# A ring that holds two kinds of weight chunks, and three pieces of late work moved behind the expert rows: one change to an eight-core encoder block

## The chip, the cores and the metric

The kernel runs on the eight cores of one Trainium2 chip. Each core owns 32 of the 256 tokens for everything that is per token, computes what all tokens need (keys, values, forget gates) for itself, and reads nearly all weights of the block from HBM. There is no exchange between the cores. The metric is the device time of the slowest core, in microseconds (us); lower is better.

## The reference

The block is one layer of a conditioned encoder, followed by a norm. Weights are float32.

```python
ada = silu(c) @ w_ada + b_ada          # shift1, scale1, gate1, shift2, scale2, gate2
h = rmsnorm(x) * (1 + scale1) + shift1
da_q, da_k, da_v, hg_q, hg_ff, hg_fb, hg_i, hg_g, g_a, g_b = split(h @ w_in)
y = sigmoid(g_a) * (diff_attention(q, k, v) @ w_branch_attn) \
  + sigmoid(g_b) * (hgrn2(q, f_fwd, f_bwd, i, g) @ w_branch_hgrn)
x = x + gate1 * (y @ w_out)
h2 = rmsnorm(x) * (1 + scale2) + shift2
# PEER: 8 heads, 128 x 128 keys; per token and head the best 16 of 256 candidates
s1, s2 = qp[:, :, 0] @ keys1, qp[:, :, 1] @ keys2
e, sc = best 16 experts and their scores
a = gelu(h2 . u[e]) * softmax(sc)
x = x + gate2 * sum_k a_k * v[e_k]
out = rmsnorm(x)
```

A core's 32 tokens times 8 heads times 16 experts are 4096 expert rows. Each expert row is 2048 numbers of u beside 2048 of v, 16 KB. They are gathered by 32 indirect transfers ("pairs" in the code), each of which brings one row to each of the 128 partitions, 2 MB.

## The kernel before, in words

**The ring.** All weights go through one ring in SBUF: 10 places of 8 KB per partition, filled two at a time, so there are 5 double places of 2 MB. A list `loads`, built ahead by `stream` calls, is the order of the loads; SP issues them one after the other (L364), each as soon as the two chunks that lay in its double place five loads earlier are used up (`used_up`, L331). A load writes 16 KB to each partition, read as one run of 16 KB from HBM.

**The stages.** First 16 loads of `w_ada` for scale1 and shift1. Then ten "units" (the list `ALL`): each works on 512 columns of a projection that all tokens need ("all-token chunks": 4 chunks, method `all_tokens`, L691, on two tiles of 128 tokens or, for the last two units, on one) and on 512 columns of one that only the core's own 32 tokens need ("own chunks": 4 chunks, `own_chunk`, L705). Between the loads of a unit lie further loads of `w_ada`, which VectorE (DVE) sums up (`ada_chunk`, L1098 to L1104). After the units come own-token projections only: `w_gb`, `w_bra`, `w_brb`, `w_out`, `w_query`. The last of these feeds the expert choice. The last columns of gate2 are computed apart: four "gate blocks" of 64 columns for each of four groups, 2 MB each (`w_gate`), which TensorE multiplies in `gate_half` (L998, L1002). The first of the four (`EARLY` = 1) comes through the ring as its last load; the other three come after the pairs.

**A unit before.** A load holds two all-token chunks or two own chunks. `unit(u, *between)` runs both all-token chunks of a load, then a small piece of other TensorE work (`between[0]`, ...), then both own chunks, then another piece, and the same again.

**The pairs.** POOL issues the indirect transfers (L431) into 6 places: one of its own (`rows`) and the 5 double places of the ring, in the order in which the ring's last loads leave them (`slot_of`). Pair n + 6 is issued when TensorE has used pair n (`v_used`). DVE multiplies the u half with h2 (L1428, "dot"), ACT applies gelu to two dots at a time (L666), DVE makes the weights `fa` of the two (L1419, L1422), and TensorE sums the v half (L1058). `route(b)` on DVE finds the experts of 4 heads (16 pairs); `route(0)` ends with the numbers of pairs 0 to 15, `route(1)` with those of pairs 16 to 31. `gates(b)` normalises the softmax whose exponentials ACT makes in `choice_exps(b)`.

**Between the query projection and the pairs.** Before the change, DVE runs `route(0)`, `gates(0)`, `route(1)`, `gates(1)` and only then the first dot. TensorE runs `early_gates()` ahead of the first pair: the spread of the final norm's gains (L1012), the sums of the first half of gate2 over partitions (L1016, L1018) and the first gate block. All waits of the order in which an engine works are written out by hand; no scheduler moves anything.

**The end.** `residual` (L1441 to L1445) adds the experts' sum times gate2 to x in three pieces (6, 1 and 1 of the 8 column blocks), the last after the last gate block; then the norm's root, the scaling and the store.

## Time and profile before

| what | us |
|---|---|
| time, median of 3 runs | 975.16 (971.61 to 976.07) |
| the profiled execution: its time | 975.27 |
| its span on the slowest core (core 4) | 973.6 |
| spans of the eight cores | 964.5 to 973.6 |

| engine, core 4 | busy us | share of the span |
|---|---|---|
| PE (TensorE matmul) | 637.1 | 65% |
| DVE (VectorE) | 284.5 | 29% |
| ACT (ScalarE) | 105.6 | 11% |
| POOL (GpSimd) | 56.9 | 6% |
| the 16 DMA engines, mean | | 90% or more in 39 of 40 slices |

A core moves 322.78 MB at a mean of 332 GB/s. The SP queue (q1) brings 246.70 MB of it, POOL's queue (q0, indirect transfers and gate blocks) 73.40 MB. The share in such a table is a mean over the span. What work is worth is decided in the stage where it lies, by what ends last there.

### The profile page before, as it was taken

To read this page: it belongs to the slowest core of one execution; us is meant where nothing else is said; L and a number is where in the kernel's file an instruction comes from. 1 tells how busy PE (TensorE), PEld (TensorE's weight loads), DVE (VectorE), ACT (ScalarE), POOL (GpSimd) and SP (SyncE) were. 2 spreads that over 40 slices of the span, in tenths; PEclk is the share of its full clock that TensorE was granted. 3 is DMA by queue.
4 is the path that set the end of the run, shared out by engine and by line. 5 is a ranking of instruction groups with operands and counts; after the bars stand their busy time and mean duration, and the time that the engine had idled before them with its cause. 6 is when DMAs were issued, how large, how long until landed. Compare 5 with 4: busy or idle time off the path is not lost.

```text
span 973.6 us, 7533 instructions; the slowest of 8 cores (964.5 to 973.6 us)
## 1 busy us (share of the span) xinstructions
PE 637.1 (65%) x3188; PEld 258.0 (27%) x3188; DVE 284.5 (29%) x391; ACT 105.6 (11%) x192; POOL 56.9 (6%) x60
## 2 busy tenths in 40 slices
PE   1574579678978797779778897674677522222226
PEld 0031133223433333334333263231233200000004
DVE  1002042354244316342440220000203634343432
ACT  0110020001110001001022332100112100000001
POOL 2000000000000000000000000000002122222210
PEclk9787588889979798889879989767567555555556
DMA  9999999999999999999999999999999999999994
GB/s 279 338 335 334 337 342 326 335 337 337 331 341 329 342 341 332 336 342 341 329 339 339 339 341 337 340 337 342 335 340 332 351 323 343 342 343 342 340 336 157
DMA packets 22940, 322.78 MB, mean 332 GB/s; under 512 B 2549, under 2 KB 2678, under 8 KB 2810
## 3 DMA queue, kind: packets, MB, share of 16 engines
q1 hardware_dynamic: 17144, 246.70, 75.1%
q0 software_dynamic: 5472, 73.40, 22.0%
q10 hardware_dynamic: 290, 2.20, 0.8%
q8 instruction: 25, 0.41, 0.2%
q14 instruction: 9, 0.07, 0.0%
HBM read 322.03 MB, written 0.26 MB: 331 GB/s over the span
## 4 chain that ended last, share of the span: by engine, by line
DMA 68%; PE 25%; DVE 4%; issue 1%; ACT 1%; SPq 0%; POOL 0%; DVEq 0%
DMA ring<-uv_dram,eidx 15%; DMA ring<-w_ada_dram 14%; PE ps L691 12%; DMA ring<-w_query_dram 6%; DMA ring<-w_k_dram 5%; DMA ring<-w_i_dram 5%; DMA ring<-w_gb_dram 5%; PE ps L705 4%; DMA ring<-w_brb_dram 3%; DMA ring<-w_out_dram 3%; DMA ring<-w_maj_dram 3%; DMA ring<-w_min_dram 3%; DMA ring<-w_half_dram 3%; DMA ring<-w_v_dram 2%; PE ps L1058 2%; DVE acc L1104 2%
## 5 line engine op out<-in xcount | busy, mean ns | idle before, releaser
L691 PE MATMUL ps<-ring,hT 128*128 128x512 f32 x576 | 284.3, 656 | 79.5 <-DMA ring<-w_i_dram 18.4
L691 PEld LDWEIGHTS ps<-ring,hT 128*128 128x128 f32 x576 | 119.9, 212 | 238.7 <-issue 150.6
L1104 DVE SCALAR_TENSOR_TENSOR acc<-ring,cs,acc 128x2048 f32<-128x2048 f32 x45 | 105.8, 2351 | 130.0 <-DMA ring<-w_ada_dram 127.0
L1058 PE MATMUL ps<-ring,fa 128*32 128x512 f32 x208 | 47.1, 1042 | 86.7 <-DVE fa L1422 86.7
L1428 DVE CUSTOM_DVE_ANT_0 ring<-ring,h2rep 128x2048 f32<-128x2048 f32 x26 | 59.7, 2295 | 88.1 <-DMA ring<-uv_dram,eidx 88.1
L753 PE MATMUL ps<-ring,csb 128*32 128x512 f32 x256 | 50.9, 939 | 46.6 <-DMA ring<-w_ada_dram 46.5
L705 PE MATMUL ps<-ring,hT 128*32 128x512 f32 x448 | 58.9, 653 | 9.3 <-DMA ring<-w_gb_dram 9.3
L431 POOL DMA_INDIRECT ring<-uv_dram,eidx x26 | 39.7, 1528 | 103.1 <-PE ps L1058 78.2
L721 PEld LDWEIGHTS ps<-consts,ps_sb 128*128 128x128 f32 x224 | 33.9, 231 | 27.6 <-issue 27.5
L1058 PEld LDWEIGHTS ps<-ring,fa 128*32 128x32 f32 x208 | 8.3, 161 | 123.8 <-DVE fa L1422 103.4
L1058 PE MATMUL ps<-rows,fa 128*32 128x512 f32 x48 | 10.9, 1001 | 45.3 <-DVE fa L1422 44.5
L705 PE MATMUL ps<-ring,yT 128*32 128x512 f32 x128 | 25.6, 941 | 20.3 <-DMA ring<-w_out_dram 20.3
L721 PE MATMUL ps<-consts,ps_sb 128*128 128x32 f32 x224 | 36.6, 313 | 1.9 <-ACT qpT L639 0.9
L481 ACT ACTIVATE ps_sb<-ps 128x512 f32<-128x512 f32 x28 | 16.7, 597 | 142.9 <-PE ps L705 142.9
L753 PEld LDWEIGHTS ps<-ring,csb 128*32 128x32 f32 x256 | 8.9, 142 | 85.2 <-DMA ring<-w_ada_dram 61.4
L705 PE MATMUL ps<-ring,h2T 128*32 128x512 f32 x128 | 21.8, 820 | 12.6 <-DMA ring<-w_query_dram 10.3
L410 POOL TENSOR_SCALAR oml<-lb 128x2048 f32<-128x2048 f32 x1 | 1.9, 1902 | 433.0 <-ACT lb L562 433.0
L705 PEld LDWEIGHTS ps<-ring,hT 128*32 128x32 f32 x448 | 13.2, 116 | 43.1 <-issue 31.7
L666 ACT ACTIVATE gel<-dots 128x2 f32<-128x2 f32 x16 | 3.3, 204 | 187.7 <-DVE dots L1428 187.7
L1428 DVE CUSTOM_DVE_ANT_0 rows<-rows,h2rep 128x2048 f32<-128x2048 f32 x6 | 13.8, 2292 | 16.8 <-DMA rows<-uv_dram,eidx 16.8
L705 PE MATMUL ps<-ring,obT 128*32 128x512 f32 x64 | 13.1, 960 | 7.1 <-DMA ring<-w_brb_dram 4.6
L1098 DVE SCALAR_TENSOR_TENSOR acc<-ring,cs,acc 128x1024 f32<-128x1024 f32 x7 | 9.0, 1285 | 22.8 <-DMA ring<-w_half_dram 22.3
(271 smaller groups left out, 382.8 us busy)
## 6 DMA issues: line engine op xcount, KB each, us to landing
ring<-w_ada_dram SPq DMA_DIRECT2D x40, 2048.0 KB, 25.3
ring<-w_ga_dram SPq DMA_DIRECT2D x8, 2048.0 KB, 21.4
ring<-w_gb_dram SPq DMA_DIRECT2D x8, 2048.0 KB, 23.2
ring<-w_out_dram SPq DMA_DIRECT2D x8, 2048.0 KB, 29.7
ring<-w_query_dram SPq DMA_DIRECT2D x8, 2048.0 KB, 27.2
ring<-w_k_dram SPq DMA_DIRECT2D x4, 2048.0 KB, 26.4
ring<-w_q_dram SPq DMA_DIRECT2D x4, 2048.0 KB, 21.5
ring<-w_v_dram SPq DMA_DIRECT2D x4, 2048.0 KB, 24.8
```

The costliest lines, as they stand in the source:

```text
L410: pool.tensor_scalar(oml[:, :, :], lb[:, :, :], -1.0, 1.0, ALU.mult, ALU.add).then_inc(S("oml_ready"), 1)
L431: pool.indirect_dma_start(out=slots[slot_of[pair % N_SLOTS]], out_offset=None, in_=a["uv"], in_offset=bass.IndirectOffsetOnAxis(ap=eidx[:, ...
L481: act.activation(dst, ps[2 + i % 2][:, :], ACT.Copy).then_inc(S("own_read"), 1)
L666: act.activation(gel[:, GROUP * g:GROUP * g + GROUP], dots[:, GROUP * g:GROUP * g + GROUP], ACT.Gelu)\
L691: mm = pe.matmul(ps[t][:, :], hT[:, 4 * j + k, P * t:P * t + P], ring[:, c % RING, k, :], start=(j == 0 and k == 0), stop=(j == 3 and k == 3))
L705: mm = pe.matmul(ps[2 + i % 2][OWN * k:OWN * k + OWN, :], lhs[:, 4 * j + k, 0:OWN], ring[:, c % RING, k, :], start=(j == 0), stop=(j == la ...
L721: mm = pe.matmul(folded[:, OWN * n:OWN * n + OWN], src[:, P * n:P * n + P], fold, start=True, stop=True)
L753: mm = pe.matmul(ps[4 + s][OWN * g:OWN * g + OWN, :], csb[:, k, :], ring[:, c % RING, g, :], start=(k == 0), stop=(k == KT - 1), tile_posi ...
L1058: mm = pe.matmul(ps[2][OWN * g:OWN * g + OWN, :], fa[:, (pair // GROUP) % 2, pair % GROUP, :], rows_of(pair, 1)[:, W * g:W * g + W], start ...
L1098: step("in_order", dve.scalar_tensor_tensor(d, w[:, 0:D // 2], cs[:, 2 * k:2 * k + 1], d, ALU.mult, ALU.add))
L1104: ins = dve.scalar_tensor_tensor(d, w, cs[:, k:k + 1], d, ALU.mult, ALU.add)
L1428: dve.tensor_tensor_reduce(rows, rows, h2rep[:, :], 1.0, 0.0, ALU.mult, ALU.add, dots[:, pair_n:pair_n + 1])\
```

## The change

Three things change; the bytes that a core reads stay the same, and so do the sizes of all matmuls.

1. In the units, a load now holds one all-token chunk beside one own chunk, in a new array `w_units` that each core is given in that order, again one run of 16 KB to a partition. The order of work in a unit becomes: one all-token chunk, a piece of other work, one own chunk, four times. The loads of `w_ada` stay at the same counts between them.
2. The first gate block leaves the ring. POOL loads it after the pairs, like the other three, in two halves of 1 MB (runs of 8 KB).
3. `route(1)` and `gates(1)` move on DVE behind the work on pairs 0 to 3; ACT's `choice_exps(1)` moves with them. The spread and the half gate sums move on TensorE ahead of pair 8 (`SPREAD_AT`), and their matmuls are put in another order: first all four with `sel`, then all four with `ones`.

```diff
-BLOCKS, FIRST, EARLY = 8, 4, 1
+BLOCKS, FIRST = 8, 4
+SPREAD_AT = TOPK // 2
@@
         for u, (name, n, tiles) in enumerate(ALL):
-            for j in range(4 // PER):
-                all_at[u] += stream("pe_used", a[name][n, j])
-                stream_ada(PER * (tiles - 1))
-                own_at[u] += stream("pe_used", a[own_names[u][0]][own_names[u][1], j])
-                if j * PER % 4 == 0 or u % 2 or j == 2:
+            for j in range(4):
+                all_part, own_part = stream("pe_used", a["w_units"][u, j])
+                all_at[u].append(all_part)
+                own_at[u].append(own_part)
+                if j < 3 or u % 2:
                     stream_ada(PER * (tiles - 1))
@@
-        for b in range(EARLY):
-            for m in range(0, HALVES, PER):
-                gate_at += stream("pe_used", a["w_gate"][b][:, m:m + PER, :, :])
@@ POOL
-            for b in range(EARLY, BLOCKS - FIRST):
-                n = PAIRS + b - EARLY
+            for b in range(BLOCKS - FIRST):
+                n = PAIRS + b
@@ ACT
-            choice_exps(1)
-            act.wait_ge(S("fg_spread"), 1)
-            act.activation(fgq[:, :], ps[6][:, :], ACT.Copy).then_inc(S("fg_kept"), 1)
             for g in range(groups):
+                if g == 2:
+                    choice_exps(1)
+                if g == SPREAD_AT // GROUP + 1:
+                    act.wait_ge(S("fg_spread"), 1)
+                    act.activation(fgq[:, :], ps[6][:, :], ACT.Copy).then_inc(S("fg_kept"), 1)
@@ PE, a unit
-                for j in range(0, 4, PER):
-                    for m in range(PER):
-                        all_tokens(u, j + m)
+                for j in range(4):
+                    all_tokens(u, j)
                     if j < len(between):
                         between[j]()
-                    for m in range(PER):
-                        own_chunk(u, j + m, hT)
-                    for later in between[j + 1:j + PER]:
-                        later()
+                    own_chunk(u, j, hT)
@@ PE, the pairs
-            early_gates()
+            pe.wait_ge(S("h2rep_ready"), 4)
             pe.wait_ge(S("own_read"), N_OWN)
             for pair in range(PAIRS):
+                if pair == SPREAD_AT:
+                    spread_and_half()
@@ DVE
             route(0)
             gates(0)
-            route(1)
-            gates(1)
             dve.wait_ge(S("h2rep_ready"), 4)
@@
             for pair_n in range(PAIRS):
+                if pair_n == 2 * GROUP:
+                    route(1)
+                    gates(1)
                 gathered(dve, pair_n)
```

**The loads.** SP's queue in unit 2, before: `w_v` is the all-token projection, `w_hq` the own one.

```order
L364 DMA ring<-w_v_dram 128x4096
L364 DMA ring<-w_ada_dram 128x4096
L364 DMA ring<-w_hq_dram 128x4096
L364 DMA ring<-w_ada_dram 128x4096
L364 DMA ring<-w_v_dram 128x4096
L364 DMA ring<-w_ada_dram 128x4096
L364 DMA ring<-w_hq_dram 128x4096
```

And the same unit now:

```order
L358 DMA ring<-w_units_dram 128x4096
L358 DMA ring<-w_ada_dram 128x4096
L358 DMA ring<-w_units_dram 128x4096
L358 DMA ring<-w_ada_dram 128x4096
L358 DMA ring<-w_units_dram 128x4096
L358 DMA ring<-w_ada_dram 128x4096
L358 DMA ring<-w_units_dram 128x4096 x2
```

The last row runs over into unit 3. The number and the places of the `w_ada` loads are the same; each of the other loads has changed its content.

**TensorE in a unit.** Here is unit 2 before; `hT` is the normalised input, the rows that don't read `ring` are the pieces in between.

```order
L691 MATMUL ps<-ring,hT 128x512 x16
L801 MATMUL ps<-consts,k_tok 128x128 x12
L705 MATMUL ps<-ring,hT 32x512 x8
L721 MATMUL ps<-consts,qpart 128x32 x4
L801 MATMUL ps<-consts,k_tok 128x128 x4
L732 MATMUL ps<-acc,ones 32x512 x4
L691 MATMUL ps<-ring,hT 128x512 x16
L721 MATMUL ps<-consts,qpart 128x32 x4
L705 MATMUL ps<-ring,hT 32x512 x8
L743 MATMUL ps<-consts,crow 128x4 x4
```

Now:

```order
L687 MATMUL ps<-ring,hT 128x512 x8
L797 MATMUL ps<-consts,k_tok 128x128 x12
L701 MATMUL ps<-ring,hT 32x512 x4
L687 MATMUL ps<-ring,hT 128x512 x8
L717 MATMUL ps<-consts,qpart 128x32 x4
L797 MATMUL ps<-consts,k_tok 128x128 x4
L728 MATMUL ps<-acc,ones 32x512 x4
L701 MATMUL ps<-ring,hT 32x512 x4
L687 MATMUL ps<-ring,hT 128x512 x8
L717 MATMUL ps<-consts,qpart 128x32 x4
L701 MATMUL ps<-ring,hT 32x512 x4
```

A double place is given back after 8 wide and 4 narrow matmuls, where before it was 16 wide ones or 8 narrow ones.

**TensorE between the last query projection and the pairs.** Before, with `h2T` the normalised input of the experts, `rows_122` the pairs' own place and `csb_90` the conditioning vector spread over columns:

```order
L705 MATMUL ps<-ring,h2T 32x512 x32
L721 MATMUL ps<-consts,ps_sb 128x32 x8
L987 MATMUL ps<-keys,qpT 32x128 x8
L1012 MATMUL ps<-quarter,sel 128x512
...
L1016 MATMUL ps<-quarter,sel 32x256
L1018 MATMUL ps<-acc,ones 32x256
L998 MATMUL ps<-quarter,sel 32x64 x4
L1002 MATMUL ps<-ring,csb_90 32x64 x64
L1058 MATMUL ps<-rows_122,fa 32x512 x4
L1058 MATMUL ps<-ring,fa 32x512 x20
```

Now:

```order
L701 MATMUL ps<-ring,h2T 32x512 x32
L717 MATMUL ps<-consts,ps_sb 128x32 x8
L979 MATMUL ps<-keys,qpT 32x128 x8
L1046 MATMUL ps<-rows_122,fa 32x512 x4
L1046 MATMUL ps<-ring,fa 32x512 x20
L1046 MATMUL ps<-rows_122,fa 32x512 x4
L1046 MATMUL ps<-ring,fa 32x512 x4
L1003 MATMUL ps<-quarter,sel 128x512
L1008 MATMUL ps<-quarter,sel 32x256 x4
L1011 MATMUL ps<-acc,ones 32x256 x4
L1046 MATMUL ps<-ring,fa 32x512 x16
```

The pairs follow the expert scores at once; the spread and the sums stand behind pair 7, and the gate block has gone to the others at the end.

**DVE around the second routing, now.** `gate` is the softmax weight, `dots` the u products; the rows L1347 to L1395 are `route(1)` and `gates(1)`, of which the first and the last stand here. Before, they stood ahead of the first dot.

```order
L1395 TENSOR_SCALAR gate<-cg,rt 128x16
L1417 ISA rows_122,dots<-rows_122,h2rep 128x2048
...
L1405 TENSOR_TENSOR av<-gel,gate 128x2
L1408 TENSOR_TENSOR fa<-consts,av 128x64
L1347 MAX vals<-sc 128x8 x2
...
L1395 TENSOR_SCALAR gate<-cg,rt 128x16
L1417 ISA ring,dots<-ring,h2rep 128x2048
```

Two groups of two pairs are done between the two routings.

## Rows read from the trace of the kernel before

**Rows 1.** The page: DMA share and GB/s in 40 slices, and the bytes.

```profile
DMA  9999999999999999999999999999999999999994
GB/s 279 338 335 334 337 342 326 335 337 337 331 341 329 342 341 332 336 342 341 329 339 339 339 341 337 340 337 342 335 340 332 351 323 343 342 343 342 340 336 157
DMA packets 22940, 322.78 MB, mean 332 GB/s; under 512 B 2549, under 2 KB 2678, under 8 KB 2810
```

**Rows 2.** The chain that ended last, by engine.

```profile
DMA 68%; PE 25%; DVE 4%; issue 1%; ACT 1%; SPq 0%; POOL 0%; DVEq 0%
```

**Rows 3.** Stretches of core 4: length, busy (PE, PEld, DVE, ACT, POOL), PEclk, DMA, GB/s.

```profile
96.00:108.00 12.00, 6.71 (x32) 1.10 (x32) 0.00 (x0) 0.00 (x0) 0.00 (x0) 0.66 1.00 328
115.00:530.00 415.00, 334.55 (x1072) 142.69 (x1073) 150.54 (x120) 44.46 (x83) 1.90 (x1) 0.87 1.00 337
780.00:950.00 170.00, 49.11 (x220) 7.94 (x212) 68.88 (x81) 2.65 (x13) 41.07 (x30) 0.55 1.00 338
```

**Rows 4.** SP's queue, core 4: line waited for: us in total, times, longest us.

```profile
SPq L331 <- PE ps L691: 293.1, 20, 19.3
```

**Rows 5.** The chain of core 4 in unit 0: start us, us, what.

```profile
145.72 16.65 PE ps L691 x32
162.37 1.90 PE ps L705 x16
```

**Rows 6.** The page, DMA issues: count, KB each, median us to landing.

```profile
ring<-w_query_dram SPq DMA_DIRECT2D x8, 2048.0 KB, 27.2
ring<-w_gate_dram SPq DMA_DIRECT2D x1, 2048.0 KB, 35.4
```

**Rows 7.** Timeline, core 4: start us, us, what [idle before <-releaser].

```profile
737.37 1.21 POOL L431 DMA_INDIRECT rows<-uv_dram,eidx  x1 [129.22 <-DVE eidx L1401]
...
744.59 3.64 PE L705 MATMUL ps<-ring,h2T 128*32 128x512 f32 x16 [4.75 <-DMA ring<-w_query_dram]
...
752.62 2.07 PE L1012 MATMUL ps<-quarter,sel 4*128 4x512 f32 x2
...
753.23 0.49 DVE L1359 MAX8 vals<-sc 128x8 f32<-128x128 f32 x2 [12.67 <-ACT sc L641]
...
761.37 0.23 DVE L1407 TENSOR_SCALAR gate<-cg,rt 128x16 f32<-128x16 f32 x1
...
762.54 0.44 PE L998 MATMUL ps<-quarter,sel 4*32 4x64 f32 x8
...
767.01 0.94 POOL L431 DMA_INDIRECT ring<-uv_dram,eidx  x1 [17.04 <-PE ps L1002]
...
769.69 2.37 DVE L1428 CUSTOM_DVE_ANT_0 ring<-ring,h2rep 128x2048 f32<-128x2048 f32 x1 [2.85 <-DMA ring<-uv_dram,eidx]
```

**Rows 8.** Core 5: span and clock, POOL's timeline, a stretch as in rows 3.

```profile
core 5: 973.4 us, clock 0.757
...
772.34 3.05 POOL L431 DMA_INDIRECT ring<-uv_dram,eidx  x1 [18.14 <-PE ps L1002]
...
770.00:780.00 10.00, 5.04 (x104) 2.29 (x100) 6.97 (x10) 0.41 (x2) 5.98 (x3) 0.71 0.89 297
```

**Rows 9.** Core 4, timeline of one group of two pairs, near the end.

```profile
935.23 2.29 DVE L1428 CUSTOM_DVE_ANT_0 ring<-ring,h2rep 128x2048 f32<-128x2048 f32 x1 [3.52 <-DMA ring<-uv_dram,eidx]
...
938.28 3.64 PE L1058 MATMUL ps<-ring,fa 128*32 128x512 f32 x16 [8.80 <-DVE fa L1422]
```

**Rows 10.** Core 4, the end: stretches as in rows 3, then the timeline.

```profile
948.00:960.00 12.00, 7.84 (x221) 4.37 (x222) 4.58 (x9) 2.29 (x4) 0.00 (x0) 0.64 0.87 300
960.00:974.00 14.00, 6.88 (x209) 6.17 (x208) 2.40 (x13) 0.77 (x2) 0.00 (x0) 0.62 0.12 48
...
955.21 2.65 PE L1002 MATMUL ps<-ring,csb 128*32 128x64 f32 x128
...
966.18 2.35 PE L1002 MATMUL ps<-ring,csb 128*32 128x64 f32 x75 [0.90 <-issue]
...
971.02 0.35 SPq L371 DMA_DIRECT2D out_dram<-sqf  x1
```

More of the change, by code:

```diff
@@ L85 @@
        ("w_maj", 0, 2), ("w_maj", 1, 2), ("w_min", 0, 1), ("w_min", 1, 1)]
-UNITS = len(ALL)
+OWN_NAMES = [("w_q", 0), ("w_q", 1), ("w_hq", 0), ("w_hq", 1), ("w_hg", 0), ("w_hg", 1)] + [("w_ga", n) for n in range(4)]
 def layer(nc, a, out):
@@ L297, in layer @@
         stream_ada(2 * KT)
-        own_names = [("w_q", 0), ("w_q", 1), ("w_hq", 0), ("w_hq", 1), ("w_hg", 0), ("w_hg", 1)] \
-            + [("w_ga", n) for n in range(4)]
         for u, (name, n, tiles) in enumerate(ALL):
@@ L1017, in early_gates @@
                               start=True, stop=False, tile_position=(0, OWN * g))
+                for g in range(NG):
                     mm = pe.matmul(ps[1][OWN * g:OWN * g + OWN, at], ones[:, 0:OWN], acc[:, GATE2 % 2, W // 2 * g:W // 2 * g + W // 2],
@@ L1020, in early_gates @@
                 mm.then_inc(S("gate_done"), 1)
-                pe.wait_ge(S("cs_spread"), 1)
-                for b in range(EARLY):
-                    for m in range(HALVES):
-                        c = gate_at[HALVES * b + m]
-                        landed(pe, c)
-                        gate_half(b, m, ring[:, c % RING, :, :].rearrange("p a n -> p (a n)")).then_inc(S("pe_used"), 1)
             for b in range(2):
@@ L1062, in _ @@
             bank7_free(pe, "x2")
-            for b in range(EARLY, BLOCKS - FIRST):
+            for b in range(BLOCKS - FIRST):
                 for m in range(HALVES):
                     pe.wait_ge(S(f"gate_in{b}{m}"), 16)
-                    mm = gate_half(b, m, rows_of(PAIRS + b - EARLY, m))
+                    mm = gate_half(b, m, rows_of(PAIRS + b, m))
                 mm.then_inc(S("gate_done"), 1)
@@ L1477, with unit_places @@
     H = HEADS * P
-    names = ["w_q", "w_k", "w_v", "w_hq", "w_ff", "w_fb", "w_i", "w_hg"]
-    w = {n: slabs(w_in[:, H * i:H * i + H]) for i, n in enumerate(names)}
-    w["w_ga"] = slabs(w_in[:, 8 * H:8 * H + D])
-    w["w_gb"] = slabs(w_in[:, 8 * H + D:])
+    cuts = {n: w_in[:, H * i:H * i + H] for i, n in enumerate(["w_q", "w_k", "w_v", "w_hq", "w_ff", "w_fb", "w_i", "w_hg"])}
+    cuts["w_ga"] = w_in[:, 8 * H:8 * H + D]
+    def unit_places(**scans):
+        part = lambda name, n: {**cuts, **scans}[name][:, W * n:W * n + W].reshape(4, 4, P, W).transpose(0, 2, 1, 3)
+        return whole(np.stack([np.stack([part(name, n), part(*OWN_NAMES[u])], 2) for u, (name, n, _) in enumerate(ALL)]))
+    units = {True: unit_places(w_maj=cuts["w_ff"], w_min=cuts["w_fb"]), False: unit_places(w_maj=cuts["w_fb"], w_min=cuts["w_ff"])}
+    w = {"w_gb": slabs(w_in[:, 8 * H + D:])}
     w["w_bra"] = slabs(x["w_branch_attn"][0])
@@ L1519 @@
             "xT": xT,
-            "w_maj": f_fwd if flipped else f_bwd,
-            "w_min": f_bwd if flipped else f_fwd,
+            "w_units": units[flipped],
         }
```

9 lines of the change are left out of this document (4 added, 5 removed).

## The prediction

> **What bounds the kernel now.** I read the page first. The DMA engines are busy for 90% or more of every slice but the last, and move 322.78 MB at a mean of 332 GB/s [rows 1]. The chain that ended last agrees: 68% of it is DMA and 25% PE [rows 2]. So the question of every edit is whether bytes, rate or idle time of the DMA engines change, and whether the end after the last byte does.
>
> The bytes don't change. Next I read stretches. From 115 to 530 us, the units, the DMA share is 1.00 at 337 GB/s; from 780 to 950 us, the pairs, it is 1.00 at 338 [rows 3]. A busy DMA engine is slower in some stretches (328 GB/s at 96 to 108 us with the same share of 1.00 [rows 3]; single slices between 323 and 351 [rows 1]), with no link to what PE or DVE do there. So a double place of 2.1 MB (2048 KB) costs 2.1 / 0.338 = 6.2 us of DMA time, and only three places have idle DMA engines at all: the start, the passage from ring to pairs, and the end.
>
> **Part 1, the units.** PE works 16.65 us on a load of two all-token chunks and 1.90 us on one of two own chunks [rows 5]: 18.6 us for two loads, while their DMA and that of the two `w_ada` loads between takes 4 x 6.2 = 24.8 us. PE keeps up. What it does is jerky: SP waited 293.1 us in 20 waits for the wide matmuls, 19.3 us at the longest [rows 4]. Five places hold 5 x 6.2 = 31 us of transfers, so a wait of 19.3 us leaves 11.7 us of work queued, and the share of 1.00 says that this was enough. After the change a place comes back after (16.65 + 1.90) / 2 = 9.3 us of PE time. The longest wait falls by about 9 us and the reserve grows by as much, but a reserve that was never used up is worth nothing. Gain: 0. The pieces in between come at most one chunk, 16.65 / 2 = 8.3 us, earlier in PE's order; if one of them then waits for DVE or ACT, PE stands still up to 8.3 us, still inside the reserve. The rate of the new array is not in the trace. 40 loads of 2.1 MB are 83.9 MB, 249 us at 337 GB/s. I take the rate of the same stretch, since runs (16 KB) and loads stay what they were. Bounds: 328 GB/s, the slow stretch, gives 255.8 us, +6.8; 351 GB/s, the best slice, gives 239.0 us, -10. Both hold for 12 to 24 us in the trace, not for 249.
>
> **Part 2, the first gate block.** It is the ring's last load, and 35.4 us under way where the query loads need 27.2 [rows 6], because from 737.37 us on POOL's indirect transfers run beside it [rows 7]. PE comes to it after the spread and the half sums and frees its place so late that POOL, 17.04 us idle, issues pair 5 only at 767.01 us [rows 7]. Does the DMA queue run dry meanwhile? On core 4 hardly: the dot of pair 2 begins at 769.69 [rows 7], so pairs 3 and 4, 12 us of work, lie ahead. On core 5, which is as slow (973.4 us [rows 8]), pair 5 is issued at 772.34 after 18.14 us, and from 770 to 780 us the DMA share falls to 0.89 at 297 GB/s [rows 8]: 10 x 0.11 = 1.1 us of idle engines, on average. The engines that had finished their part of pair 4 had nothing, though others were still at it.
>
> With the block gone, the last query load is the ring's last. Its place is free when PE has used it, 744.59 + 3.64 = 748.2 us [rows 7], so pair 5 is issued at about 749, 18 us earlier than now. Is there a hole ahead of the pairs, since 6.2 us of filling go? No: pair 0 is issued at 737.37, 7 us before the last query load lands, and four further places free themselves by then. Every pair lands 6.2 us earlier: pair 0 at 751, pair 1 at 757, pair 2 at 769.69 - 6.2 = 763.5. The filling comes back at the end as 2 more transfers of 1 MB on POOL's queue. Gain: the hole, 1.1 us on core 5, about 0.3 on core 4; I take 0.7. From below it is bounded by 0 (the engine that ends last may never have been idle in the hole), from above by 1.5.
>
> At the end PE has four blocks instead of three. A block takes 2.65 us [rows 10] and its transfer 6.2, so each is done before the next has landed, and after the last half the same 2.35 us of PE and the same steps to the store at 971.02 follow [rows 10]. Cost: 0.
>
> A rule of the Trainium skill bears on this move. By "DMA: Bandwidth & Descriptors", section "Latency and other measured facts", two of the sixteen DMA engines usually lag, and this is put down to queues filled by software, which is POOL's. The trace shows the spread of the engines: the share is 0.87 from 948 to 960 us and 0.12 from 960 to 974 [rows 10]. By that rule the spread would grow with the software queue's bytes, 73.4 to 75.5 MB, by 3% of it, 0.2 us; by the rows alone 0.
>
> **Part 3, the second routing.** From 753.23 to 761.37 + 0.23 us, 8.4 us, DVE runs `route(1)` and `gates(1)` ahead of the first dot [rows 7]. The first dots gain from the move: pair 1 can be weighed at 757.3 + 2.29 + 0.76 = 760.4 (0.76 is the step from the end of a dot to the PE's start, 938.28 - 937.52 [rows 9]), PE is done with pair 0 at 762 and with pair 1 at 764, and pairs 6 and 7 are issued then; before, PE was still at the gate block until pair 5 could go out at 767.01 [rows 7]. After pair 3 DVE is away for 8.4 us. A group of two pairs lasts 12.4 us, DVE's part of it is at most 2 x 2.29 + 0.76 = 5.3 us [rows 9], so 7.1 are free and the rest, 1.3 us, is late. ACT loads two tables more for the exponentials; it is idle in that time. Pair 16 needs the numbers of `route(1)`, which are there at about 772.5 + 8.4 = 781 us; POOL issues it only when pair 10 is used, and that lands at 751 + 10 x 6.2 = 813.
>
> The spread and the half sums take PE from 752.62 to 762.54, 9.9 us [rows 7]. Behind pair 7 they stand in the gap of a group: PE works 3.64 us and waits 8.80 [rows 9]. 9.9 - 8.8 = 1.1 us late, less if the new order is faster. Both delays reach POOL as issues 1 us late, with 3 or more pairs, 19 us, queued. Cost 0; without that cover 1.3 + 1.1 = 2.4 us. A gain beyond the hole, already counted in part 2, is excluded, since there is no other idle DMA time here.
>
> **Sum.** 0 - 0.7 + 0 + 0 = -0.7 us against the profiled execution's own 975.27, of which 973.6 is span: 974.6. That execution lies 0.1 above the median, so the median to expect is 974.5.
>
> A second rule of the Trainium skill weighs against any larger gain. "HBM Reference", section "Specifications (TRN2)", says that two cores share the bandwidth of their domain. By it, idle time of one core's engines is partly used by its neighbour already, and the gain would be under 0.7; no row here can tell.
>
> **Rivals.**
>
> *A, the new array is read more slowly, and the kernel gets slower.* Mechanism: 83.9 MB come from one array that each core has in its own order, and the DMA rate in the units falls. It decides from 331 GB/s down, where the 249 us become 253.5, +4.5; at 328, +6.8: 975.3 + 6.8 - 0.7 = 981.4. For it: with the share at 1.00 every loss of rate is a loss of time, and the rate does wander at a share of 1.00 [rows 3]. Against it: run, load and order of addresses inside a load stay.
>
> *B, the end is evened out.* Until the last half lands at 966.18 us the engines idle on average for 12 x 0.13 = 1.6 us and 6.2 - 14 x 0.12 = 4.5 us [rows 10], 6.1 in all. If an engine lags because of where the hole and the ring's last load left it, the last byte comes up to 6.1 us earlier: 975.3 - 6.1 = 969.2. For it: the hole and the spread are both signs of the same laggard. Against it: 170 us of pairs lie between, in which places are given out by the slowest engine alone.
>
> *C, the cover of part 3 fails.* The dots come late enough that the queue has gaps at 780 to 800 us: 975.3 + 2.4 = 977.7. For it: on core 5, 12 us queued were not enough. Against it: now there are 19.
>
> *D, nothing.* The hole was never on the path of the last engine: 975.3 in the profiled execution.
>
> *E, the opposite of A.* At 343 GB/s, which single slices reach, the 83.9 MB take 244.6 us, -4.4: 975.3 - 4.4 - 0.7 = 970.2.
>
> **How the numbers follow.** A measurement of this kernel can tell about 0.5%, 4.9 us, from no change. Forecast with D, which differ by less than the runs do: 0.62, all within 0.5%. C: 0.07, within 0.5%. A: 0.11, of which 0.10 is slower by over 0.5%. B: 0.14, of which 0.13 is faster by over 0.5%. E: 0.06, of which 0.05. Faster 0.18, same 0.72, slower 0.10. The range reaches to 969.5, nearly all of B and E, and to 979.0, with C and the beginning of A: under 2 in 10 is left out.
>
> **What would show it.** Right: in the profile after, the DMA share from 115 to 530 us still 1.00 and the rate 336 to 339; SP's longest wait for the wide matmuls near 10 us instead of 19.3; pair 5 issued about 749 us and pair 6 about 762; no slice under 0.97 around 770 to 780 on any core; the second routing near 772 to 781; the last half landing and the store at nearly the same times as now. Wrong: a share of 1.00 at a lower or higher rate in the units (A or its opposite); a share under 0.97 at 780 to 810 (C); the stretch from 948 us to the end shorter by more than 2 us (B).

## The result and the profile after

The changed kernel takes 964.27 us (median of 7 runs, 962.55 to 966.02); the kernel before, run beside it, 975.05 (7 runs, 970.71 to 977.58). The ratio is 0.9891, with a 95% interval of 0.9863 to 0.9920: 10.8 us faster. Forecast were 974.5 us and a range of 969.5 to 979.0. The forecast was wrong, and the result lies outside its range. Executions in which one of the chip's two dies ran over 1% longer than the other at a lower clock are left out of all ratios and of the table by clock below.

The page of after, slowest core (core 4): DMA share and GB/s in 40 slices, bytes, and the chain by engine, to be read against [rows 1, 2].

```profile
DMA  9999999999999999999999999999998999999995
GB/s 273 337 345 336 345 343 344 339 343 345 338 346 341 346 346 341 343 341 346 344 341 344 342 345 342 343 341 346 339 345 281 336 346 344 350 342 351 344 331 200
DMA packets 23084, 322.78 MB, mean 336 GB/s; under 512 B 2565, under 2 KB 2694, under 8 KB 2826
...
DMA 70%; PE 23%; DVE 5%; issue 1%; SPq 0%; ACT 0%; POOL 0%; DVEq 0%; POOLq 0%
```

The bytes are the same; the mean rate is 336 GB/s instead of 332. One slice now stands out, the 31st, with 281 GB/s and a share below 90%. Four stretches of core 4 (columns as in [rows 3]: length, busy us of PE, PEld, DVE, ACT, POOL, granted clock, DMA share, GB/s):

```profile
96.00:108.00 12.00, 6.02 (x36) 1.07 (x32) 0.00 (x0) 0.00 (x0) 0.00 (x0) 0.64 1.01 344
115.00:530.00 415.00, 361.14 (x1104) 146.88 (x1097) 153.06 (x122) 49.59 (x90) 2.06 (x1) 0.87 1.00 343
720.00:730.00 10.00, 7.39 (x80) 3.44 (x77) 5.22 (x20) 3.35 (x6) 3.70 (x4) 1.00 0.63 235
780.00:950.00 170.00, 57.98 (x567) 15.97 (x567) 64.67 (x81) 5.21 (x17) 36.80 (x28) 0.59 0.99 344
```

The units move 343 GB/s instead of 337 at the same share of 1.00, but so do the loads of `w_ada` ahead of them (344 instead of 328) and the pairs behind (344 instead of 338), which no edit touches. A pair of single profiles therefore can't say where the 10.8 us come from. SP's longest wait for a place in the units, from 115 to 530 us, is 13.6 us instead of 19.3 [rows 4] (columns: us in total, times, longest):

```profile
SPq L325 <- PE ps L701: 346.3, 38, 13.6
```

The passage to the pairs, core 4, POOL and DVE, against [rows 7, 8]; everything stands some 12 us earlier:

```profile
725.39 1.21 POOL L425 DMA_INDIRECT rows<-uv_dram,eidx  x1 [129.20 <-DVE eidx L1389]
...
733.66 0.94 POOL L425 DMA_INDIRECT ring<-uv_dram,eidx  x1 [2.08 <-PE ps L701]
748.97 0.94 POOL L425 DMA_INDIRECT rows<-uv_dram,eidx  x1 [14.37 <-PE ps L1046]
...
767.14 0.23 DVE L1395 TENSOR_SCALAR gate<-cg,rt 128x16 f32<-128x16 f32 x1
767.41 2.29 DVE L1417 CUSTOM_DVE_ANT_0 ring<-ring,h2rep 128x2048 f32<-128x2048 f32 x1
```

Pair 5 is issued 8.3 us behind pair 0, and no longer 29.6 (767.01 - 737.37 [rows 7]); the second routing has ended at 767.14 + 0.23 us, and the dot behind it starts at once, so its data were there already and it is late by a little. But ahead of the pairs there is now a hole: from 720 to 730 us the engines are busy for 0.63 of the time (above), 3.7 us idle.

The end, against [rows 10]: the stretches from 935 us, and the store.

```profile
935.00:947.00 12.00, 7.98 (x316) 6.60 (x316) 0.90 (x2) 2.08 (x3) 0.00 (x0) 0.78 0.98 340
947.00:961.00 14.00, 8.03 (x250) 7.11 (x242) 3.40 (x16) 0.77 (x2) 0.00 (x0) 0.62 0.25 102
...
958.68 0.35 SPq L365 DMA_DIRECT2D out_dram<-sqf  x1
```

In the last 26 us the engines idle for 12 x 0.02 + 14 x 0.75 = 10.7 us; before, it was 12 x 0.13 + 14 x 0.88 = 13.9. That looks like rival B, but it is one core of one execution each. As a mean of the eight cores the last 26 us hold 10.3 us of idle before and 10.5 after, so nothing moved there.

### The profile page after: what moved, and what is told of

The parts are those of the page before. It is cut to its first block, busy times and chain, and to the rows that moved or that the text cites. A ratio compares the mean times of both kernels' runs of the same rounds, so it can differ in the third digit from the quotient of the medians.

```text
span 961.1 us, 7536 instructions; the slowest of 8 cores (954.5 to 961.1 us)
## 1 busy us (share of the span) xinstructions
PE 648.7 (68%) x3188; PEld 257.9 (27%) x3188; DVE 284.3 (30%) x391; ACT 108.3 (11%) x194; POOL 60.0 (6%) x62
## 4 chain that ended last, share of the span: by engine, by line
DMA 70%; PE 23%; DVE 5%; issue 1%; SPq 0%; ACT 0%; POOL 0%; DVEq 0%; POOLq 0%
DMA ring<-w_units_dram 18%; DMA ring<-w_ada_dram 18%; DMA ring<-uv_dram,eidx 15%; PE ps L687 9%; DMA ring<-w_out_dram 6%; PE ps L701 5%; DMA ring<-w_gate_dram 3%; DMA ring<-w_bra_dram 3%; DMA ring<-w_query_dram 3%; DVE acc L1092 2%; DMA ring<-w_half_dram 2%; DMA ring<-w_gb_dram 2%; PE ps L1046 2%; DVE ring L1417 1%; PE ps L717 1%
## 5 line engine op out<-in xcount | busy, mean ns | idle before, releaser
L687 PE MATMUL ps<-ring,hT 128*128 128x512 f32 x576 | 298.1, 676 | 53.1 <-DMA ring<-w_units_dram 51.1
L701 PE MATMUL ps<-ring,hT 128*32 128x512 f32 x448 | 63.0, 655 | 7.3 <-DMA ring<-w_gb_dram 7.3
L1046 PE MATMUL ps<-rows,fa 128*32 128x512 f32 x48 | 11.6, 1060 | 54.8 <-DVE fa L1408 54.8
L717 PEld LDWEIGHTS ps<-consts,ps_sb 128*128 128x128 f32 x224 | 33.6, 227 | 24.7 <-issue 24.6
L701 PE MATMUL ps<-ring,h2T 128*32 128x512 f32 x128 | 19.5, 745 | 11.5 <-DMA ring<-w_query_dram 9.2
L701 PEld LDWEIGHTS ps<-ring,hT 128*32 128x32 f32 x448 | 10.8, 113 | 38.7 <-issue 28.6
L1417 DVE CUSTOM_DVE_ANT_0 rows<-rows,h2rep 128x2048 f32<-128x2048 f32 x6 | 13.8, 2292 | 23.8 <-DMA rows<-uv_dram,eidx 23.8
L425 POOL DMA_INDIRECT rows<-uv_dram,eidx x6 | 7.7, 1277 | 176.8 <-DVE eidx L1389 129.2
## 6 DMA issues: line engine op xcount, KB each, us to landing
ring<-w_units_dram SPq DMA_DIRECT2D x40, 2048.0 KB, 23.6
ring<-w_out_dram SPq DMA_DIRECT2D x8, 2048.0 KB, 29.9
ring<-w_half_dram SPq DMA_DIRECT2D x4, 2048.0 KB, 23.6
```

The costliest lines, as they stand in the source:

```text
L425: pool.indirect_dma_start(out=slots[slot_of[pair % N_SLOTS]], out_offset=None, in_=a["uv"], in_offset=bass.IndirectOffsetOnAxis(ap=eidx[:, ...
L687: mm = pe.matmul(ps[t][:, :], hT[:, 4 * j + k, P * t:P * t + P], ring[:, c % RING, k, :], start=(j == 0 and k == 0), stop=(j == 3 and k == 3))
L701: mm = pe.matmul(ps[2 + i % 2][OWN * k:OWN * k + OWN, :], lhs[:, 4 * j + k, 0:OWN], ring[:, c % RING, k, :], start=(j == 0), stop=(j == la ...
L717: mm = pe.matmul(folded[:, OWN * n:OWN * n + OWN], src[:, P * n:P * n + P], fold, start=True, stop=True)
L1046: mm = pe.matmul(ps[2][OWN * g:OWN * g + OWN, :], fa[:, (pair // GROUP) % 2, pair % GROUP, :], rows_of(pair, 1)[:, W * g:W * g + W], start ...
L1417: dve.tensor_tensor_reduce(rows, rows, h2rep[:, :], 1.0, 0.0, ALU.mult, ALU.add, dots[:, pair_n:pair_n + 1])\
```

## The experiments

The experiments ran on four chips, each beside the kernel before on the same chip, whose median was 970.0 to 970.6 us on all four; which chip the first comparison used is not on record. Idle time of a core's queue is, in this section, the length of a stretch less the summed time of its data packets (those over 4 bytes) over 16 engines. The rows show nearly the same as a share; with the 4-byte packets counted as well, the idle in the units is 0.6 us lower in every kernel.

### Which part of the change it is

e1: the kernel before, whose unit weights lie in one array in the order of loading (`a[name][n, j]` becomes `a["w_units"][u, 2 * j]`, the own chunks `2 * j + 1`). e2: the changed kernel with the units' old loads and order back, so that only the gate block, routing and half sums are moved. e3: the changed kernel with ten arrays of 8 MB in place of one. e4: the kernel before with only the mixed loads and the alternating order:

```diff
-                for j in range(0, 4, PER):
-                    for m in range(PER):
-                        all_tokens(u, j + m)
-                    if j < len(between):
-                        between[j]()
-                    for m in range(PER):
-                        own_chunk(u, j + m, hT)
-                    for later in between[j + 1:j + PER]:
-                        later()
+                for j in range(4):
+                    all_tokens(u, j)
+                    if j < len(between):
+                        between[j]()
+                    own_chunk(u, j, hT)
```

> The kernel before, instruction for instruction; only the unit weights lie in one array in the order in which they are loaded (40 loads of 2 MB: two all-token chunks, two own chunks, ...), and the seven arrays and the two per-core arrays they came from are gone. Theory P (where the arrays lie in HBM sets the rate of all loads): as the changed kernel, ratio 0.989, about 964 to 966 us, and 340 to 343 GB/s at a DMA share of 1.00 already from 16 to 115 us, where no unit weight is read. Theory O (the order of work and loads in the units): 1.000, 975 us, 331 to 337 GB/s there. Theory L (the gate block, routing and sums moved behind pairs): 1.000.

> Only the gate block, the second routing, and the spread and half sums are moved as in the changed kernel; the units, their arrays and their loads are those of before. Theory L: 0.989, 964 us. Theories P and O: 0.999 to 1.000, 974 to 975 us (0 to 1 us of it the hole at 770 to 780 us, which should be gone in either case).

> The changed kernel with its one array of unit weights cut into ten arrays of 8 MB, one for each unit; the instructions stay. Theory O or L: 0.989, 964 us, since nothing of the order changes. Theory P: another placement, so anything from 0.989 to 1.000; a value near 1.000 would show placement alone to be enough.

> The kernel before with only the units changed (one all-token chunk beside one own chunk in the one new array, and PE's order in a unit); gate block, routings and sums stay as before. Theory P and theory O: 0.989 to 0.991, 964 to 966 us. Theory L: 1.000, 975 us.

Measured against before: e1 0.9997 (0.9969 to 1.0025), e2 1.0018 (1.0002 to 1.0035), e3 0.9916 (0.9892 to 0.9939), e4 0.9906 (0.9885 to 0.9926). The array in itself does nothing, the two later parts bring nothing by themselves, and the units alone bring all of it. What in the units, the profile of e1 shows; core 0, columns as in [rows 3]:

```profile
115.00:530.00 415.00, 366.08 (x1058) 151.86 (x1051) 151.13 (x120) 44.54 (x83) 1.90 (x1) 0.79 0.98 327
...
470.00:480.00 10.00, 10.00 (x44) 4.12 (x43) 4.18 (x4) 0.88 (x2) 0.00 (x0) 0.82 0.51 172
```

With the old order the DMA engines do run dry in the units: half of 470 to 480 us is idle, with PE busy all the time. In the recorded profile of before they did not. The granted clock is lower here, 0.79 against 0.87 [rows 3].

### How a queue runs dry, and on which cores

The theory from here on, H: two wide chunks in a row hold one place of the ring so long that the queue empties; the new order frees a place after half as much work. Rivals: Q, the pieces between the chunks come earlier and free banks and engines; M, the mixed content of a load is what helps. Three further executions of the kernel before without an edit (e5, e14, e16) and one of after (e15):

> The kernel before itself, once more, for a profile beside the others. Theory H (held places: two wide chunks in a row hold one ring place for 16 to 20 us, and the load queue then runs dry): queue idle of 4 to 10 us per core between 100 and 530 us, as in the kernel with one array, and none worth naming with the new order. Rival M (content of a load, no idle): no idle, only lower rates.

> The kernel before, a further execution. If the low rate of the first profile (338 GB/s in 240 to 530 us, 340 behind) belongs to the kernel: again below 339 behind 530 us. If it belongs to that execution: 342 to 343 behind 530 us, and idle of 4 to 7 us in the units.

> The kernel before once more on the same chip: as for the other look at it.

> The changed kernel, a further execution: 343 to 344 GB/s in 240 to 530 us and idle under 1 us there, whichever of the two answers holds for the kernel before.

e14 shows it within one execution. Core 1 and core 4, spans with mean clock, and below them the stretch 440 to 470 us, first core 1, then core 4 (columns as in [rows 3]):

```profile
core 1: 969.9 us, clock 0.759
...
core 4: 955.4 us, clock 0.775
```

```profile
440.00:470.00 30.00, 30.00 (x69) 11.70 (x67) 11.25 (x8) 3.96 (x7) 2.43 (x1) 0.81 0.89 314
...
440.00:470.00 30.00, 26.56 (x90) 11.21 (x83) 11.29 (x10) 2.48 (x6) 1.90 (x1) 0.94 0.99 342
```

Core 4's wide matmuls in the same stretch (start us, us, what):

```profile
441.17 14.00 PE L691 MATMUL ps<-ring,hT 128*128 128x512 f32 x32
```

Core 1, granted a clock of 0.81, loses a tenth of its DMA time while PE is busy without a pause; core 4, at 0.94, loses nothing. 32 wide matmuls, the work on one load, take 14.00 us on core 4 and 17.09 on core 1 (below), a ratio of 0.82. In e5 the boundary does not follow the dies: in these 30 us cores 2 to 5 had 0.81 and moved 291 to 317 GB/s at shares of 0.87 to 0.94, cores 0, 1, 6 and 7 had 0.91 to 1.00 and moved 341 to 345. Core 1 of e14 where it goes wrong, from the timeline (start us, us, what), and below it the stretch 468 to 474 us:

```profile
453.05 17.09 PE L691 MATMUL ps<-ring,hT 128*128 128x512 f32 x32
453.23 0.33 SPq L364 DMA_DIRECT2D ring<-w_maj_dram  x1
...
470.22 0.33 SPq L364 DMA_DIRECT2D ring<-w_half_dram  x1
470.64 0.38 SPq L364 DMA_DIRECT2D ring<-w_ga_dram  x1
471.14 2.29 PE L705 MATMUL ps<-ring,hT 128*32 128x512 f32 x16
```

```profile
468.00:474.00 6.00, 6.00 (x34) 1.91 (x32) 0.61 (x1) 0.60 (x1) 0.00 (x0) 0.81 0.34 120
```

SP issues a load at 453.23 and the next at 470.22, since the place it needs holds the two wide chunks. By the packets' records, the last packet of the loads queued before had ended at 468.3. The same read for all loads, as the time by which the load issued before is still to run at the moment of an issue, is the reserve. Packets are counted off to loads in the order of their start, so this is when the queue as a whole runs out; the 16 engines do not end together, and in the recorded profile of before the last signal of a load comes some 2.6 us later. The transfer of one load takes 6.2 us:

| kernel | idle, 115 to 530 us, mean of cores | loads issued with under 6.2 us ahead, of about 66 | smallest reserve of a core, mean | ratio |
|---|---|---|---|---|
| before, recorded profile | 0.5 us | 11.5 | 4.1 us | 1 |
| e5, e14, e16: before | 4.8, 4.0, 3.5 | 12.4, 13.8, 12.9 | 1.3, 1.9, 2.6 | 1 |
| e4: units' new order alone | 0.8 | 2.4 | 5.0 | 0.9906 |
| after, e15: after | 0.5, 0.7 | 1.8, 3.4 | 5.9, 4.4 | 0.9891 |

A load that is issued with less than one transfer ahead of it is a near miss. The recorded profile of before had nearly as many near misses as the others, but a smallest reserve of 4.1 us. H had expected 4 to 10 us of idle on every core of before; e5's had 1.8 to 7.0, and in e14 four cores had under 1. What the recorded profile lacked was a core at the low clock in the wrong moment: from 440 to 470 us, where e14 ran dry, its eight cores were granted 0.93 to 1.00.

How much of the time the idle explains: on the slowest core it is 6.3, 9.9 and 9.0 us in e5, e14 and e16, and 0.3 to 1.8 in after, e4, e10, e11 and e15. That is some 7.5 of the 9 to 11 us. The rest goes with the rate while the engines are busy, 340 to 341 GB/s from 240 to 530 us in the old order and 343 to 344 in the new one; what makes that difference was not separated.

The page had a sign of the thin reserve, which I did not read: the load in the units that was under way the shortest. First the row of before, then the units' row of after (count, KB, median us to landing):

```profile
ring<-w_hg_dram SPq DMA_DIRECT2D x4, 2048.0 KB, 17.2
```

```profile
ring<-w_units_dram SPq DMA_DIRECT2D x40, 2048.0 KB, 23.6
```

17.2 us is less than three transfers of 6.2 us in a ring of five places.

With the new order the low clock does no harm. In e4 six of the cores were granted 0.81 from 440 to 470 us, at shares of 0.98 to 1.00. Core 2 of after, the same stretch:

```profile
440.00:470.00 30.00, 29.93 (x86) 11.72 (x85) 10.22 (x9) 2.56 (x5) 0.00 (x0) 0.81 1.00 345
```

The spans and clocks of all cores say this over many executions on the four chips. 72 of the old order (before, e1, e2) and 26 of the new (e3, e4, e9, e10, e11, e15), cores sorted by their mean granted clock:

| mean clock of the core | old order: mean span | new order: mean span |
|---|---|---|
| under 0.730 | 966.5 us (46 cores) | 957.7 us (5) |
| 0.730 to 0.745 | 964.6 (270) | 956.0 (8) |
| 0.745 to 0.760 | 961.6 (157) | 956.8 (23) |
| 0.760 to 0.775 | 958.6 (85) | 956.5 (61) |
| 0.775 and more | 956.0 (18) | 956.2 (111) |

At a high clock a core is as fast with either order. The old order loses 10.5 us from the highest to the lowest clock, the new one 1.5. The time is that of the slowest core: on average 969.0 of span in the old order and 959.1 in the new, while the fastest core has 957.0 and 953.5. The counts show one thing more: with the new order more cores are at the higher clocks. Whether PE's shorter bursts do that was not tested. The clock by itself is neither the cost nor the gain: e7 and e13 below are slow at mean clocks of 0.76 to 0.79, and e8 is fast at 0.69 to 0.73.

### Taking H apart

e6: the new loads and order, with the pieces between shifted to where they stood before (this diff and e7's are shown against e4):

```diff
                 for j in range(4):
                     all_tokens(u, j)
-                    if j < len(between):
-                        between[j]()
+                    if j % 2 and j - 1 < len(between):
+                        between[j - 1]()
                     own_chunk(u, j, hT)
+                    if j % 2 and j < len(between):
+                        between[j]()
```

e7: the new loads, but PE in the old order, all-token, all-token, own, own; SP's counts of used chunks follow the order, which is not shown here:

```diff
-                for j in range(4):
+                for j in range(0, 4, 2):
                     all_tokens(u, j)
+                    all_tokens(u, j + 1)
...
                     own_chunk(u, j, hT)
+                    own_chunk(u, j + 1, hT)
```

e13 is the reverse: the old loads, PE in the alternating order (the diff of e4's `unit` above, and the counts). e8 is the kernel before with half of each wide chunk's matmuls left out, so that it no longer computes the block and shows only what the time does; e12 is the same with the new order:

```diff
-                for k in range(4):
+                for k in (0, 2):
                     for t in range(tiles):
```

> The new loads and the new order of chunks, but the pieces of attention and gates between stand where they stood before, behind two chunks of each kind. Theory H: the gain stays, 0.989 to 0.993. Rival Q (the pieces between run earlier and so free the engines and banks earlier): the gain is gone, 0.998 to 1.002. Rival M (an own chunk and an all-token chunk in one load move or are used better, in whatever order): the gain stays.

> The new loads (one all-token chunk beside one own chunk), but the tensor engine takes both all-token chunks of two loads first and then both own chunks, as before: a place is held through two wide chunks again, and the second is freed right behind. Theory H: the gain is gone or turns into a loss, 0.998 to 1.006. Rival M (content of a load): the gain stays, 0.989 to 0.993. Rival Q (pieces between): the gain is gone, 0.998 to 1.002.

> The old loads (two all-token chunks in one, two own chunks in the next), but the tensor engine alternates: all-token, own, all-token, own, with the pieces between at their new places. The all-token load is then held through two wide chunks and an own chunk, and the own load is freed one wide chunk later than before. Theory H: no gain or a loss, 1.000 to 1.020, with queue idle in the units of 5 to 25 us. Rival (the alternation itself, by shorter bursts of the tensor engine or earlier pieces between, brings the gain): 0.989 to 0.993.

> The kernel before with its old loads and old order, but half of each all-token chunk's matmuls left out (contraction blocks 0 and 2 of 4), so that two wide chunks hold a place about 10 us instead of 19. All loads and all other work stay. Theory H: as good as the new order, 0.987 to 0.993. Rival M and rival Q: nothing, 0.998 to 1.002, since neither the loads nor the places of the pieces changed.

> The mixed loads and alternating order alone, and half of each all-token chunk's matmuls left out (contraction blocks 0 and 2 of 4). Theory H: with the new order the queue no longer runs dry, so shorter wide chunks add nothing: equal to the kernel with the new order and all matmuls within 0.2%, 0.987 to 0.991. Rival (the time follows the tensor engine's work or its clock): another 3 to 8 us, 0.981 to 0.986.

| kernel | loads | PE's order | ratio (95%) | idle in the units | smallest reserve, mean |
|---|---|---|---|---|---|
| e7 | mixed | old | 1.030 (1.0234 to 1.0367) | 34.7 us | -2.8 us |
| e13 | old | alternating | 1.0222 (1.0151 to 1.0293) | 22.5 | 0.2 |
| before (e5) | old | old | 1 | 4.8 | 1.3 |
| e6 | mixed | alternating, pieces late | 0.9957 (0.9925 to 0.9988) | 4.0 | 1.5 |
| e4 | mixed | alternating | 0.9906 (0.9885 to 0.9926) | 0.8 | 5.0 |
| e8 | old, half the work | old | 0.9877 (0.9819 to 0.9935) | 0.4 | 8.7 |
| e12 | mixed, half the work | alternating | 0.9911 (0.9885 to 0.9937) | 0.4 | 6.4 |

Core 1 of e7, e13 and e8, the stretch 320 to 530 us of each, in this order:

```profile
320.00:530.00 210.00, 156.90 (x500) 66.17 (x498) 75.12 (x50) 16.57 (x31) 2.00 (x1) 0.87 0.91 309
```

```profile
320.00:530.00 210.00, 168.82 (x524) 69.15 (x526) 74.58 (x53) 21.35 (x36) 3.18 (x1) 0.87 0.93 319
```

```profile
320.00:530.00 210.00, 130.56 (x430) 52.66 (x430) 72.58 (x53) 26.07 (x43) 1.90 (x1) 0.76 1.00 344
```

And SP's queue on the same cores, the wait for the wide or, in e7, the own chunk's matmuls (us in total, times, longest us):

```profile
SPq L333 <- PE ps L707: 557.8, 52, 26.1
```

```profile
SPq L332 <- PE ps L692: 388.3, 20, 25.3
```

```profile
SPq L331 <- PE ps L691: 204.4, 20, 13.1
```

Read together: where SP waits 25 to 26 us for a place, the kernel is 22 to 29 us slower, and the idle of the queue accounts for most of it (e7: 34.7 - 4.8 = 29.9 us more idle, for 0.03 x 970 = 29 us; e13: 22.5 - 4.8 = 17.7 for 21.5). H had the direction of both and not the size: it allowed up to 1.006 for e7 and 1.020 for e13. Mixing the loads without the order (e7), or the order without the loads (e13), is worse than before, because then a place waits for work on another load's chunks: M falls. e8 reaches the gain with the old loads and the pieces at their old places, at a clock of 0.76: M, which needs other loads, can't give that. Q isn't excluded by e8: with less work in the wide chunks the pieces come earlier in time too, and DVE's wait for a piece around 356 us is 19.3 us on core 0 of e8 where it is 33.1 in e5. What tells H from Q are e13, in which the pieces come at their new places and the kernel is slower all the same, and e6, below. e12 then adds nothing, as H says (960.93 us beside 959.59 for e11 on the same chip); a rival that puts the time down to PE's work or to its clock had forecast 0.981 to 0.986.

e6 is a partial miss. I had forecast under H that the gain stays in full, and under Q that it is gone; about half went. The idle says which half. As a mean of the cores, the kernel before (e5, e14, e16) has its idle in three places: 0.7 to 1.1 us from 260 to 290 us, 0.6 to 1.1 from 360 to 390, and 1.4 to 1.8 from 430 to 480. In e6, whose pieces stand where they did, the first and the third are down to 0.2 and 0.1: that is H alone. The second has grown to 3.4, a hole on every core between 370 and 385 us; core 1 of e6:

```profile
375.00:385.00 10.00, 5.92 (x20) 2.06 (x18) 9.69 (x6) 0.00 (x0) 0.00 (x0) 0.97 0.62 218
```

The clock is high here, and DVE is the busy engine. DVE's timeline says why, first e6, then e4, core 1 of each (start us, us, what, [idle before <-releaser]):

```profile
372.51 0.17 DVE L1254 RECIPROCAL sm<-sm 128x2 f32<-128x2 f32 x1 [32.79 <-ACT sm L551]
...
373.24 9.71 DVE L1102 SCALAR_TENSOR_TENSOR acc<-ring,cs,acc 128x2048 f32<-128x2048 f32 x4
```

```profile
359.63 0.17 DVE L1252 RECIPROCAL sm<-sm 128x2 f32<-128x2 f32 x1 [22.77 <-ACT sm L551]
...
360.36 9.71 DVE L1100 SCALAR_TENSOR_TENSOR acc<-ring,cs,acc 128x2048 f32<-128x2048 f32 x4
```

DVE stands before an instruction of the attention that waits for a piece between, and four sums over `w_ada` chunks are queued behind it, with two places. In e6 the piece comes later and DVE waits 32.79 us for it instead of 22.77; SP's longest wait for DVE to free a place is 19.4 us there. So Q was right in part: the pieces' new places free DVE earlier, and DVE gives places back. It is again a place held long, through another engine.

### The hole ahead of the pairs

e9: after with the first gate block as the ring's last load again, used straight behind the queries; e10 is after itself, e11 is e4 once more, all on one chip. The diff shows the parts that matter; the loads that the ring gets again and POOL's shorter list are left out.

```diff
-BLOCKS, FIRST = 8, 4
+BLOCKS, FIRST, EARLY = 8, 4, 1
...
+            for b in range(EARLY):
+                for m in range(HALVES):
+                    c = gate_at[HALVES * b + m]
+                    landed(pe, c)
+                    gate_half(b, m, ring[...]).then_inc(S("pe_used"), 1)
             pe.wait_ge(S("own_read"), N_OWN)
```

> The changed kernel with one thing put back: the first gate block comes through the ring again as its last load and is used straight behind the queries, ahead of the pairs; spread, half sums and second routing stay behind the first pairs. Theory H with the passage: the load covers the stretch between the last query load and the first pair, in which the changed kernel's queue ran dry for up to 4 us on some cores, and the block is no longer read behind the pairs. Ratio to the changed kernel 0.996 to 0.999, to the kernel before 0.986 to 0.990. Rival (that hole is hidden because the slowest core does not have it, or the queries' data come later by as much): the same as the changed kernel within 0.1%.

> The changed kernel itself beside the others: 0.989 to 0.991. A hole of up to 4 us in the load queue between 715 and 730 us on some cores.

> The kernel before with the mixed loads and the alternating order alone, once more, beside the changed kernel on one chip. If the later gate block, spread and routing cost or bring nothing: equal to the changed kernel within 0.15%. If the hole ahead of the pairs counts: 1 to 3 us faster than the changed kernel, 0.986 to 0.990.

Measured: e9 960.45 us, 0.9911 (0.9890 to 0.9931); e10 961.96, 0.9921 (0.9903 to 0.9939); e11 959.59, 0.9886 (0.9868 to 0.9904). e9 and e10 lie 0.001 above what was expected of them against before; e9 is at 0.9984 of e10, as expected. Core 5 of e10 and of e9, 720 to 730 us:

```profile
720.00:730.00 10.00, 7.58 (x77) 3.13 (x72) 4.89 (x18) 2.97 (x6) 4.04 (x4) 0.92 0.61 217
```

```profile
720.00:730.00 10.00, 7.36 (x80) 3.99 (x84) 5.92 (x25) 4.04 (x7) 3.09 (x3) 1.00 1.00 338
```

The hole is there in after and gone in e9, as forecast. What it is worth can't be measured: over the cores it is 1.3 us on average in after (700 to 780 us; 1.8 in e10), against 0.7 in e9 and 0.9 in e11. e10, with the most idle, is the slowest of the three, but e11 is ahead of e9 with slightly more idle; the intervals of e10 and e11 just touch. The kernel before with the units' new order alone, with nothing of the other two parts, had the lowest median on this chip, 2.4 us below after, and e4, the same kernel on e3's chip, stood 1.1 us below e3. That parts 2 and 3 cost 1 to 2 us is likely from this and not settled.

## Why the prediction was wrong

**The first step fell, and by it the result.** "a reserve that was never used up is worth nothing. Gain: 0", in part 1. The arithmetic before it took five full places, 31 us, and took off the longest wait, 19.3, to find 11.7 us left. But while SP waits for a place, that place has no transfer to come. Only four loads can be ahead, 4 x 6.2 = 24.8 us, and 24.8 - 19.3 leaves 5.5; and they need not all be ahead in full. In that very profile core 4 had a load issued with 4.1 us ahead, and about one load in six had less than one transfer. The reserve was not 11.7 us but 4. Then the step took one execution's share of 1.00 as that of the kernel. In three later executions of before the queue was idle for 3.5 to 4.8 us in the units as a mean of the cores and up to 9.9 us on one core, and it is the slowest core that is timed. The wide chunks' 16.65 us [rows 5] are a time at one clock: in these executions they took 14.0 us where the granted clock was 1.00, 17.1 where it was 0.81, and up to 19.3 where its mean was 0.72. Measured alone, the term is -9.1 to -11.1 us (e4 and e11, 0.9906 and 0.9886 of 970), as large as the whole change.

**The steps on PE's pace.** "The longest wait falls by about 9 us": it fell by 5.7, to 13.6. The direction was right, the size was not: 9.3 us is an average over two loads, while the longest wait, from 117.1 us on, has 2.8 us in it until PE begins, 9.8 us of the wide chunk, which at that moment is slower than the 8.3 us of [rows 5], and 1.1 of the narrow one. "The pieces in between come at most one chunk, 16.65 / 2 = 8.3 us, earlier" was counted as harmless and worth nothing; e6 shows that these places are worth 0.005, half of the result, because the sums that DVE has queued behind the attention hold places too.

**Part 2.** The gain, a hole filled, was sized at 0.7 us. That hole went: from 770 to 780 us core 5 has a share of 0.98 instead of 0.89 [rows 8]. Pair 5 came 8.3 us behind pair 0 (forecast 11.6) and pair 6 at 23.6 us (forecast 24.6). "Is there a hole ahead of the pairs, since 6.2 us of filling go? No" is the second step that failed: 3.7 us on core 4. It argued with the landing of the last query load, 7 us behind the issue of pair 0. A landing is that of the slowest engine. In after the 16 engines report the ends of their parts of that load between 722.7 and 730.9 us, and pair 0 is issued only at 725.39; at 728 us 3 of the 16 engines have data to move, and the others had finished and had nothing.

**Part 3.** Cost 0 stands: the second routing and the spread lie beside transfers, and from 780 us the share is 0.99 to 1.00 (rival C falls). e2 with parts 2 and 3 alone, 1.0018 (1.0002 to 1.0035), lies 2.4 us on the slow side of the sum for them, -0.7. Part of that may be the hole ahead of the pairs.

**The rivals.** A fell: the one array is read as fast as ten, and e1 with it is at 0.9997. E, the opposite of A, had the look of after's profile, 343 GB/s in the units, and a time of 970.2; but its mechanism was the array, and e1 excludes it. B, the end, is 3.2 us less idle on core 4 of after, but not as a mean of the cores, and e2 has the same edits there and no gain. D came near for parts 2 and 3 only. None of the rivals was the right one; a rival "the ring has no reserve in other executions" was missing.

**Still open.** The recorded profile of before reached 975.27 us in another way: hardly any idle, clocks of 0.84 to 0.90 in the units, but 0.8 to 2% less rate in every stage; from 540 to 700 us, behind the units, 339 GB/s as a mean of the cores where the later executions of before had 342. So the low rate does not come with the kernel on every execution, and the held places explain the gain where it was measured again, not this one profile. Whether the low rate belongs to that execution or to its chip is not known: the median of before was 975.05 us in the first comparison and 970.0 to 970.6 on the four chips of the experiments. No profile of the changed kernel showed such a rate; how it would fare there is not known.

## What to carry over

A DMA share of 1.00 in one profile does not say that a stage has reserve: read how much is still queued when each load is issued, or at least the shortest time from issue to landing, against the ring's full depth. Count how long a place is held, with everything that stands between its first and last use, at the lowest clock that the core may be granted; here an order that shortens the holding time without adding a byte was worth 1%, and half of that edit cost 2 to 3%. While the issuing engine waits for a place, that place counts for nothing in the reserve. Compare the spans of all cores over several runs: where spans fall as the clock rises, look for an engine that is nearly on the path and that one profile hides.

## What the runs showed of the hardware

- In the units the granted clock of many cores stood at 0.81 for tens of microseconds, and 32 wide matmuls took 17.09 us for 14.00. The core with the low clock and the one without can be in one execution. The Trainium skill, "TensorE: Matmul & The Clock Gate", section "Seeing it yourself", gives a peak-current limiter that takes a whole die to 13/16 of the clock, 0.8125. The value agrees with the 0.81 in the trace. The die does not always: in e14 the four cores 0 to 3 had it in 440 to 470 us, but in e5 cores 2 to 5, two of each die.
- The 16 engines end their parts of one load at different times: on core 4 of after they reported the last ring load between 722.7 and 730.9 us, 8.2 us for a load whose share of the rate is 6.2. The mean share over 10 us shows the idle this leaves (0.63), the time of landing does not.
- Between executions of one kernel the rate of a stretch with a share of 1.00 differed by 1%: 339 GB/s and, three times, 342 from 540 to 700 us, as means of the cores, in four executions of before.
